# The remainder of the down weights: split between VectorE and GpSimd, or made by VectorE alone

### What does this kernel compute?

```python
def swiglu(h, wg, wu, wd):
    return (jax.nn.silu(h @ wg) * (h @ wu)) @ wd
...
    def expert_block(acc, blk):
        tok, wt, e = blk
        y = swiglu(xt_pad[tok], w_gate[e], w_up[e], w_down[e]) * wt[:, None]
        return acc.at[tok].add(y), None
```

### What was edited?

The half on GpSimd (`lo_half`) and its semaphore `d_lo_p` are removed. VectorE makes the whole remainder in one operation, at the place where it made its half. TensorE's down products wait for VectorE's semaphore and no longer for GpSimd's.

```diff
-    d_his, d_lo_v, d_lo_p = sem("d_his"), sem("d_lo_v"), sem("d_lo_p")
+    d_his, d_lo_v = sem("d_his"), sem("d_lo_v")
...
-        def lo_half(e, n):
-
-            pool.wait_ge(d_his, e + 1)
-            s = (n + 2) % SLOTS
-            pool.tensor_tensor(Wd_lo[s][:, 1, :], Wd[s][:, 1, :], d_hi(n)[:, 1, :], ALU.subtract).then_inc(d_lo_p, 1)
-
...
         def expert(e, n, first=False, last=False):
-            lo_half(e, n)
             if not first:
                 scatter_e(e - 1, n - 1, first=isinstance(e, int) and e - 1 < 2)
...
             dve.wait_ge(d_his, e + 1)
             s = (n + 2) % SLOTS
-            dve.tensor_tensor(Wd_lo[s][:, 0, :], Wd[s][:, 0, :], d_hi(n)[:, 0, :], ALU.subtract).then_inc(d_lo_v, 1)
+            dve.tensor_tensor(Wd_lo[s], Wd[s], d_hi(n), ALU.subtract).then_inc(d_lo_v, 1)
...
             pe.wait_ge(d_lo_v, e + 1)
-            pe.wait_ge(d_lo_p, e + 1)
             pe.wait_ge(hT_lo_made, e + 1)
```

### What did one profiled run look like?

One profiled execution on the slowest core, in us unless ns is written; L12 is line 12 of the kernel. 1 busy time (PEld: TensorE's weight loads), 2 busy tenths in 40 slices (PEclk: granted clock), 3 DMA queues, 4 the chain that ended last, 5 costly groups with the idle time before them and its releaser, 6 DMA issues.

```text
span 1007.8 us, 13810 instructions
## 1 busy us (share of the span) xinstructions
PE 922.6 (92%) x4338; PEld 677.6 (67%) x4338; DVE 743.2 (74%) x1255; ACT 664.4 (66%) x858; POOL 605.0 (60%) x255
## 2 busy tenths in 40 slices
PE   6999699899998999999999899999999998999920
PEld 2666475568654777777777677777777776777710
DVE  0559956667856888787878778888787877878627
ACT  2344245752225888888888788887888887888731
POOL 1327042000004788878887578888888885888635
PEclk9999799999999999999999999999999999999975
DMA  9461003341573799999999999999999999999653
GB/s 350 174 209 42 0 1 137 123 172 43 232 310 119 280 357 372 342 370 348 371 360 359 364 373 358 361 363 368 356 365 357 363 351 336 354 343 364 185 157 125
DMA packets 52527, 275.01 MB, mean 273 GB/s; under 512 B 10472, under 2 KB 11240, under 8 KB 26640
## 3 DMA queue, kind: packets, MB, share of 16 engines
q1 hardware_dynamic: 34704, 232.86, 60.4%
q0 software_dynamic: 16048, 39.90, 15.7%
q10 hardware_dynamic: 1744, 1.86, 0.6%
HBM read 257.77 MB, written 33.57 MB: 289 GB/s over the span
## 4 chain that ended last, share of the span: by engine, by line
PE 79%; DVE 9%; DMA 6%; ACT 3%; issue 2%; POOL 1%; SPq 0%; ACTq 0%; POOLq 0%; DVEq 0%
PE bank L1486 70%; PE bank L1491 9%; DMA W<-in_w_e_up 4%; DVE sel L1104 2%; DVE top L1098 2%; DVE sh_acc L1470 1%; DMA y_rows<-y,idx_u 1%; ACT w_hi L896 1%; DMA yr<-y_rows 0%; DMA rel<-in_rel_bias 0%; DVE oh L1302 0%; DVE w_lo L1360 0%; DVE bn L1456 0%; DVE xgT_lo L1376 0%; DVE sh_acc L1453 0%
## 5 line engine op out<-in xcount | busy, mean ns | idle before, releaser
L1360 DVE TENSOR_TENSOR w_lo<-W,w_hi 128x2048 fp32r<-128x2048 f32 x128 | 296.4, 2321 | 107.9 <-ACT w_hi L896 107.9
L633 POOL TENSOR_TENSOR w_lo<-W,w_hi 128x1024 fp32r<-128x1024 f32 x64 | 218.4, 3413 | 103.2 <-ACT w_hi L951 103.2
L896 ACT ACTIVATE w_hi<-W 128x2048 fp32r<-128x2048 f32 x128 | 244.8, 1915 | 51.8 <-PE bank L1486 43.6
L1486 PE MATMUL bank<-w_hi,xgT_hi 128*96 128x512 f32 x512 | 207.3, 405 | 2.9 <-issue 1.7
L1486 PE MATMUL bank<-w_hi,xgT_lo 128*96 128x512 f32 x512 | 203.2, 397 | 0.0
L1486 PE MATMUL bank<-w_lo,xgT_hi 128*96 128x512 f32 x512 | 201.7, 394 | 0.0
L617 POOL DMA_INDIRECT y_rows<-y,idx_u x64 | 193.7, 3027 | 13.1 <-issue 8.6
L611 POOL DMA_INDIRECT xg<-x_rows,idx_u x64 | 113.3, 1770 | 23.5 <-issue 19.0
L951 ACT ACTIVATE w_hi<-W 128x2048 fp32r<-128x2048 f32 x64 | 122.4, 1912 | 0.0
L1486 PE MATMUL bank<-w_hi,hT_hi 128*128 128x512 f32 x256 | 105.7, 413 | 2.8 <-POOL w_lo L633 2.8
L1486 PEld LDWEIGHTS bank<-w_hi,xgT_hi 128*96 128x96 f32 x512 | 83.2, 163 | 36.3 <-issue 2.6
(11 more groups left out here) (228 smaller groups left out, 1384.7 us busy)
## 6 DMA issues: line engine op xcount, KB each, us to landing
W<-in_w_e_gate SPq DMA_DIRECT2D x64, 1024.0 KB, 10.9
W<-in_w_e_up SPq DMA_DIRECT2D x64, 1024.0 KB, 17.9
W<-in_w_e_down SPq DMA_DIRECT2D x64, 1024.0 KB, 13.1
w_chan<-in_w_chan SPq DMA_DIRECT2D x4, 1024.0 KB, 26.1
y_rows<-zeros POOLq DMA_DIRECT2D x8, 512.0 KB, 7.6
w_out_sb<-in_w_out SPq DMA_DIRECT2D x2, 2048.0 KB, 8.6
yr<-y_rows SPq DMA_DIRECT2D x8, 512.0 KB, 6.2
xT<-in_xT SPq DMA_DIRECT2D x4, 512.0 KB, 11.1
```

The costliest lines, as they stand in the source:

```text
L633: pool.tensor_tensor(Wd_lo[s][:, 1, :], Wd[s][:, 1, :], d_hi(n)[:, 1, :], ALU.subtract).then_inc(d_lo_p, 1)
L896: act.activation(gu_hi(n, j), half(Wgu[(n + 2) % SLOTS], j), ACT.Copy).then_inc(gu_his, 1)
L1360: dve.tensor_tensor(half(Wgu_lo[s], j), half(Wgu[s], j), gu_hi(n, j), ALU.subtract).then_inc(gu_los, 1)
L1486: return pe.matmul(dst, lhsT, rhs, start=start, stop=stop)
```

### How long did it take before?

| what | value |
|---|---|
| median of 3 runs | 1011.06 us |
| the profiled execution's own time | 1009.54 us |
| its span | 1007.8 us |
| experts' stage, about | 315 to 967 us of the span |
| one expert in steady work | about 10 us |
| 600 to 700 us: TensorE busy | 99.72 us |
| 600 to 700 us: VectorE busy | 81.30 us |
| 600 to 700 us: ScalarE busy | 83.18 us |
| 600 to 700 us: GpSimd busy | 86.04 us |
| 600 to 700 us: moved by DMA | 362 GB/s |
| VectorE half remainder (L1409) | x64, median 1226 ns |
| GpSimd half remainder (L633) | x64, 2335 to 3692 ns, median 3440 ns |
| VectorE gate/up remainder, 2048 columns (L1360) | x128, median 2294 ns |
| one-hot table on VectorE (L1302) | x64, median 544 ns, longest 2237 ns |

### What happened to the run time?

The edit saved 0.62% of the run time.

| | before | after |
|---|---|---|
| median of 13 runs each | 1011.67 us | 1006.38 us |
| lowest to highest | 1009.02 to 1016.97 us | 1003.64 to 1009.94 us |
| profiled execution's own time / span | 1009.54 / 1007.8 us | 1007.77 / 1006.0 us |

The ratio is 0.9938, with a 95% interval of 0.992 to 0.9956: the kernel became faster by some 6 us, more than the range of the prediction allowed. The profiled execution of before lies near the lowest time of its kernel and that of after doesn't, so the two traces differ by only 1.8 us.

A forecast was written before the change was run, and what follows sets the result against it. The prediction took TensorE, busy 99.7% of the steady stretch, as the bound. From 1011.06 us it took 1 us for disturbed experts and 0.75 us for the last, giving 1009.3 us, 8 times in 10 between 1007.0 and 1011.8.

The forecast's parts named there:

- Nothing in steady experts: Experts with weights on time: VectorE's added 1.1 us fit its 1.25 us gap, GpSimd's relief brings nothing: 0 us.
- Disturbed experts, -1 us: Experts with late weights: one-hot table ready some 1.2 us sooner at two places, about half surviving: -1 us.
- TensorE as the bound: Steady stretch: TensorE, busy 99.7%, sets the pace of about 10 us per expert; VectorE has nearly 1.9 us of room.
- The last expert, -0.75 us: At the last expert, TensorE's 2.82 us wait for GpSimd's half shortens by 0.75 us; nothing behind takes that back.
- The risk named for the other side: VectorE, busy 9.2 of 10 us, delays table and TensorE; 0.05 us per expert, about 1014 us; slower: chance 0.16.

### Why was the prediction wrong?

**The main cause.** The kernel became 0.62% faster, and that came from GpSimd's subtraction being gone in the first 63 experts. With the change made in those and the last expert left as it was, the ratio was 0.9955; with the last expert alone changed it was 0.9988. With GpSimd's half simply left out and VectorE's half as before, it was 0.9913, so the subtraction's absence suffices. The forecast gave these 63 experts 1 us, and they gained about 4.6 us: that is the step that failed. Two things that the subtraction did are seen in the traces, it put off the indirect transfers and it blocked VectorE's one-hot table; how the 4.6 us divide between them is not shown.

**Nothing in steady experts: right as to VectorE, wrong as to GpSimd.** The forecast said that VectorE's added 1.1 us fit into its gap and that GpSimd's relief brings nothing. The first half holds: the gap shrank from 1.25 to 0.54 us and a steady expert takes 9.98 us, as before. The second half left something out. It looked only for waits of TensorE on GpSimd. But GpSimd also issues the indirect transfers. In each steady expert the one that stores results went out 1.7 us earlier (2.5 us behind the table instead of 4.2) and the one that gathers tokens 3.3 us earlier (4.5 instead of 7.9). With those stores held back to about their old place the kernel after took 0.9965 instead of 0.9938, and the kernel without GpSimd's half 0.9961 instead of 0.9913: 2.7 us, not clear of zero, and 4.8 us, barely clear of it. Through which wait earlier transfers would help is not shown.

**Disturbed experts, -1 us: the term was too small.** The forecast counted two places of 1.2 us and kept half. The 63 experts gained about 4.6 us. It priced only the table's 1.2 us as one trace showed it, and this trace was of a quick execution. With the subtraction there, weights late by 1.5 us led to a table of 2.19 us, TensorE standing 2.54 us, a granted clock of 0.50 afterwards and 24.3 us for two experts; after the change, weights late by 1.56 us led to 0.94 us of waiting, full clock and 21.2 us, where two undisturbed experts take 20.0. The forecast had no term for the clock. Over the runs the mean clock was 0.9669 to 0.9680 before, by the set of runs, and 0.9718 after; at 0.9680 a span of 1012 us loses 32.4 us of full-clock time, at 0.9718 one of 1007 us loses 28.4 us. Most of both lies outside the experts (all but some 1.7 us in the trace of the kernel before); the difference of 4.0 us is an account, not a proof of the cause.

**The blocked table as the mechanism: its price is seen in place, but it is not shown to carry the gain.** Among the twelve places where, in the traces of the kernels before and after and of seven changed ones, weights were late by more than 1.4 us, two experts took 22.9 to 25.4 us in the four with a blocked table and 21.2 to 22.9 us in the eight without. At some 2.5 us apiece, two blocked tables in an execution would make 5 us (an estimate from these places), which is enough for the whole. But when GpSimd had to wait for the table, no table was blocked and the ratio was 1.0008; that change also put the subtraction and the store off in just these experts, which may have cost what it saved. When the table was made earlier, the ratio was 0.9962, through a steady expert of 9.62 us, and the mean clock stayed at 0.9667; there the clock fell behind weights that were late by 3.2 and 3.8 us, with no table in it, so this run decides nothing on the blocked table. Two runs free of blocked tables thus kept the low clock of the kernel before (0.9675 and 0.9667), the second for a reason of its own, while every kernel without the subtraction in the first 63 experts had 0.9703 to 0.9725. (With the last expert alone changed it was 0.9690. A spare subtraction on GpSimd beside VectorE's longer one had 0.9708, but in that kernel an expert took 10.55 us and no weights were late.) One more pattern goes with this: the longest single wait of ScalarE for weights was 2.1 us in the three traces with the subtraction at or near its place and the table in its old one, and 1.0 to 1.6 us in the six without it. Through which operation the subtraction makes these waits longer and the clock lower stays open.

**TensorE as the bound: not quite.** It was 99.7% busy, but making the one-hot table earlier shortened the steady expert from 9.98 to 9.62 us with the same products. So 0.36 us of its time per expert hung on VectorE's table, though the profile counts it as busy. Behind it stood the weights: with the shorter expert ScalarE waited 59.9 us for them instead of 6.6. The whole stage is thus near what the transfers deliver, 10.06 to 10.08 us per expert on average in both. That may be why the moment of other transfers matters; it was not tested by itself.

**The last expert, -0.75 us: the size about right, the path wrong.** The forecast shortened TensorE's wait and said that nothing behind it takes that back. The wait did fall, from 2.82 to 1.96 us. But in the trace of the kernel after, TensorE's clock fell to its lower level behind it, and the last product ended at 966.47 instead of 966.20 us. What brought the end forward is GpSimd's store of the expert before, which had stood behind the subtraction: it went out at 961.26 instead of 963.29 us, and the first rows, which wait for it, were read back from 966.02 instead of 967.93 us. Counted from VectorE's last product of gate and up (957.42 and 957.90), both came about 1.5 us sooner. The run with the last expert alone changed was 0.12% faster (1.2 us, interval -0.39% to +0.15%), so that the forecast of 0.75 us fits is in part luck.

**The risk named for the other side did not come.** VectorE with 9 of 10 us filled didn't hold up TensorE measurably: against GpSimd's half left out with VectorE's half short, the kernel after is 0.25% slower, with intervals that overlap. (Its price of about 1014 us does not follow from its terms either: 64 times 0.05 us are 3.2 us, which added to the forecast give 1012.5 us.)

### What carries over to other kernels?

When work is taken off an engine that also issues transfers, ask when those transfers now go out, and don't stop at who waited for the work. An engine at 99.7% busy can still hang on another one: look whether one of its operations starts within 0.2 us of its releaser in every round. Where executions of one kernel differ by 1%, one trace shows mechanisms but not sizes. A second number per run, such as the mean granted clock, sorts kernels, but ask what lowered it in each before taking it for the cause: here both a blocked table and late weights did.

### What did the runs show of the hardware that was not expected?

- GpSimd's subtraction of 128x1024 took 2.34 us alone, 3.4 us beside a VectorE subtraction of 1.23 us and 4.99 us beside one of 2.28 us; VectorE's table of 0.54 us took up to 2.24 us beside GpSimd's. Operations of VectorE that read PSUM (the tokens' remainder, 0.54 us) kept their time beside it.
- GpSimd's issue of an indirect store took 1.45 us in the median where GpSimd's half was left out and VectorE's short, and 3.32 us in the kernel before, where one of VectorE's 128x2048 subtractions ran beside it, which was itself hardly slowed (2.36 us instead of 2.29).
- A spare operation for which nobody waits is not free: with the subtraction on unneeded data the kernel after took 1036.89 us instead of some 1006 to 1008, since it reached into VectorE's next pair in the steady experts.
